# Pacing the weight stream: each 1 MB chunk of a decoder layer's weights waits for the chunk two ahead of it to land

## The chip, the cores and the metric

The kernel runs on the eight cores of one Trainium2 chip. The time is device microseconds (us) of the slowest core. Before the change it took 162.46 us, the median of two runs (161.86 to 163.07).

## The reference: what is computed

One post-norm decoder layer in fp32, 256 positions by 1024 channels:

```python
proj = jnp.einsum('bsd,de->bse', x, w_in[l])             # q | k | v | xr | gr, 512 columns each
attn = moba_attention(q, k, v)                           # one block of 256 keys: causal, ALiBi
xr   = causal_depthwise_conv(xr, conv_w[l], conv_b[l])
lru  = rg_lru(xr, ...) * jax.nn.gelu(gr)                 # linear recurrence over positions
mix  = jnp.einsum('bse,ed->bsd', jnp.concatenate([attn, lru], axis=-1), w_out[l])
x = layer_norm(DEEPNORM_ALPHA * x + mix, ln1_g[l], ln1_b[l])
h = jnp.square(jax.nn.relu(jnp.einsum('bsd,df->bsf', x, w_up[l]) + b_up[l]))
h = jnp.einsum('bsf,fd->bsd', h, w_down[l]) + b_down[l]
x = layer_norm(DEEPNORM_ALPHA * x + h, ln2_g[l], ln2_b[l])
```

The weights are `w_in` 1024x2560, `w_out` 1024x1024, `w_up` 1024x4096 and `w_down` 4096x1024, all fp32: 46 chunks of 1 MB.

## The kernel before, in words

**The split.** Each core finishes 32 of the 256 positions. It computes keys, values and the recurrence for all positions up to its own, and everything behind that for its own 32 rows. So each core reads all 46 MB of weights, and no core talks to another.

**The ring.** The weights come as 46 chunks, each 128 partitions by 2048 floats (8 KB in a partition). Chunk `n` goes to slot `n % RING` of the tile `ring`, which has 17 slots (L72, L153). The order is XR 0 and 1, K 2 and 3, Q 4 and 5, V 6 and 7, GR 8 and 9, OUT 10 to 13, UP 14 to 29, DN 30 to 45 (L49).

**The order of the transfers.** SyncE issues all of them, in one loop written out by hand (L188 to L202). In front of the loop stand chunk 0, the transposed input `xt` (1 MB), the small `rows` and the small `par` (L184 to L187). The gate weights follow chunk 1 (L202). Three waits are in the loop: chunk 15 (and so all behind it) waits until TensorE has read `rows`, which lies in slots 15 and 16 (L192); a chunk from 17 on waits until TensorE is done with the chunk that had its slot, 17 back (`used`, L160, waited for at L194); the last chunk goes as four pieces of 512, 256, 128 and 128 KB, with a semaphore each (L197). Behind the loop stand the wait for `y` and the transfer of the output (L203, L204).

**What landing means.** Each slot has a semaphore `slot_in`, and `arrived(n)` (L156) is the count that it has when chunk `n` has landed. TensorE waits for `arrived(n)` ahead of the first matmul with chunk `n`.

**TensorE's order.** Projections (`channels` L255, `own_rows` L298, `values` L319) with the gates, scores and attention between them, the mix (L372), the first layer norm, `up` (L389, one chunk per call), `down` (L404, half a chunk per call) and the second layer norm. The matmuls of L437 (`keep_busy`) work on the identity and on nothing else.

Of the kernel before, what the change touches and what calls it, by code (L numbers as in the profile page):

```python
# [39 lines left out]
LAST = [(0, QW // 2), (QW // 2, QW * 3 // 4), (QW * 3 // 4, QW)]  # L40
CHUNK = 2048
RING = 17
BLK = 64
WARM = {23: 3, 24: 3, 25: 3, 26: 3, 27: 6, 29: 3}
ALPHA = 2.0 ** 0.25
# [17 lines left out]
def hybrid_layer(nc, xt_d, w_in_d, w_out_d, w_up_d, w_dn_d, gate_d, par_d, rows_d, out_d):  # L63
    with ExitStack() as ctx:
        def sb(name, shape):
            return ctx.enter_context(nc.sbuf_tensor(name, shape, F32))

        def sem(name):
            return ctx.enter_context(nc.semaphore(name))


        ring = sb("ring", [P, RING, CHUNK])  # L72
        xt = sb("xt", [P, KT, SEQ])
        xq = sb("xq", [P, QW])
        par = sb("par", [P, N_PAR])

        rows = ring[0:G, RING - 2:, :].rearrange("p r c -> p (r c)")[:, 0:N_ROWS]
        ident = sb("ident", [P, P])
# [40 lines left out]

        slot_in = [sem(f"slot_in{n}") for n in range(RING)]  # L120
        last_in = [sem(f"last_in{n}") for n in range(1 + len(LAST))]
# [31 lines left out]
        def slot(n):  # L153
            return ring[:, n % RING, :]

        def arrived(n):  # L156

            return slot_in[n % RING], 16 * (n // RING + 1)

        def used(n):  # L160

            if n < K0:
                return xr_ok, 2 * (n - XR0 + 1)
            if n < Q0:
                return k_ok, 2 * (n - K0 + 1)
            if n < V0:
                return q_ok, 1
            if n < GR0:
                return v_ok, 2
            if n < OUT0:  # L170
                return gr_ok, 1
            if n < UP0:
                return mix_used, n - OUT0 + 1
            if n < DN0:
                return up_used, n - UP0 + 1
            return down_used, n - DN0 + 1
# [4 lines left out]
        @block.sync  # L181
        def _(sy):

            sy.dma_start(slot(0), w_in_d[0]).then_inc(slot_in[0], 16)  # L184
            sy.dma_start(xt[:, :, :], xt_d).then_inc(xt_in, 16)
            sy.dma_start(rows, rows_d).then_inc(rows_in, 16)
            sy.dma_start(par[:, :], par_d).then_inc(par_in, 16)  # L187
            for n in range(1, N_CHUNKS):  # L188
                src = (w_in_d[n] if n < OUT0 else w_out_d[n - OUT0] if n < UP0 else w_up_d[n - UP0] if n < DN0
                       else w_dn_d[n - DN0])  # L190
                if n == RING - 2:
                    sy.wait_ge(spread_ok, N_ROWS // 512)  # L192
                if n >= RING:
                    sy.wait_ge(*used(n - RING))  # L194
                if n == N_CHUNKS - 1:

                    for h, c in enumerate([slice(0, D)] + [slice(D + G * a, D + G * b) for a, b in LAST]):  # L197
                        sy.dma_start(slot(n)[:, c], src[:, c]).then_inc(last_in[h], 16)
                else:
                    sy.dma_start(slot(n), src).then_inc(slot_in[n % RING], 16)  # L200
                if n == 1:
                    sy.dma_start(gate_c, gate_d).then_inc(gate_in, 16)  # L202
            sy.wait_ge(y_ok, 1)  # L203
            sy.dma_start(out_d, y[:, :]).then_inc(out_done, 16)  # L204
            sy.wait_ge(out_done, 16)
# [3 lines left out]
        def _(pool):  # L209
# [23 lines left out]
            for h in range(2):  # L233
                r = slice(h * BLK, (h + 1) * BLK)
                if h == 1:
# [475 lines left out]
def _layouts(inp):  # L711
# [11 lines left out]
        "gates": np.ascontiguousarray(np.stack([np.asarray(inp["w_rg"])[0], np.asarray(inp["w_ig"])[0]])  # L723
                                      .reshape(2, JT, P, BLK).transpose(2, 0, 1, 3)),
        "par": np.ascontiguousarray(np.concatenate(
# [41 lines left out]
```

## Time and profile before

| | before |
|---|---|
| median of two runs | 162.46 us (161.86 to 163.07) |
| the profiled execution, its own time | 161.94 us |
| its span, first to last instruction, slowest core (core 5) | 160.2 us |
| spans of the eight cores | 157.8 to 160.2 us |
| TensorE busy with matmuls | 120.4 us (75%) |
| VectorE, ScalarE, GpSimd busy | 32.2, 29.6, 6.1 us |
| read from HBM by this core | 49.60 MB, 310 GB/s over the span |

The profile is of one execution. It gives busy times by engine and by line, the share of time in which the core's 16 DMA engines work and the rate at which they move bytes, the moments at which an instruction waited and for whom, and the chain of work that ended last. "Issue to landing" of a transfer runs from SyncE's issuing instruction (SPq in the rows) to the last of its semaphore increments. The 1.7 us between the span and the execution's own time lie around the first and last instruction.

### The profile page before, as it was taken

How to read it: one execution, taken by the hardware profiler on the slowest of the kernel's cores; microseconds unless marked ns; L12 is line 12 of the kernel's file. 1: busy time of each engine (PE TensorE's matmuls, PEld its weight loads, DVE VectorE, ACT ScalarE, POOL GpSimd, SP SyncE). 2: the span in 40 equal slices, each digit the busy share in tenths (PEclk: the TensorE clock that was granted, in tenths of full speed). 3: DMA queues.
4: the chain of work that ended last, by engine and by line, in shares of the span. 5: the costliest groups of instructions: out<-in, count | busy, mean ns of one | idle time of the engine just before them, and what ended most of it. 6: DMA issues, size and time to landing. Idle time of an engine off the chain costs nothing.

```text
span 160.2 us, 2081 instructions; the slowest of 8 cores (157.8 to 160.2 us)
## 1 busy us (share of the span) xinstructions
PE 120.4 (75%) x897; PEld 64.5 (40%) x897; DVE 32.2 (20%) x89; ACT 29.6 (18%) x56; POOL 6.1 (4%) x22
## 2 busy tenths in 40 slices
PE   0009999999999899999759994467725764778970
PEld 0007868658888643457322220013311211213440
DVE  0006009950002446603140120031000000000023
ACT  3000020240299752526110010000100000000000
POOL 7000520000000000000000000000000000000000
PEclk9999999987999999999987999555895555555697
DMA  4999999999999999999999999999999999999910
GB/s 127 223 309 309 344 340 331 346 350 335 333 346 346 329 352 348 350 327 329 350 329 337 331 286 323 344 348 321 301 342 354 356 317 366 329 344 334 269 63 33
DMA packets 7649, 49.87 MB, mean 311 GB/s; under 512 B 980, under 2 KB 1364, under 8 KB 1748
## 3 DMA queue, kind: packets, MB, share of 16 engines
q1 hardware_dynamic: 7640, 49.74, 93.6%
q8 instruction: 7, 0.11, 0.3%
q14 instruction: 2, 0.02, 0.0%
HBM read 49.60 MB, written 0.13 MB: 310 GB/s over the span
## 4 chain that ended last, share of the span: by engine, by line
PE 48%; DMA 44%; SPq 4%; DVE 2%; issue 1%; ACT 0%
DMA ring<-w_dn_dram 21%; PE bank L259 21%; DMA ring<-w_up_dram 17%; PE bank L325 9%; DMA xt<-xt_dram 7%; PE bank L417 4%; SPq L200 3%; PE bank L252 3%; PE bank L305 2%; PE bank L437 2%; PE bank L292 2%; PE bank L372 2%; PE bank L394 1%; PE bank L359 1%; PE bank L339 1%
## 5 line engine op out<-in xcount | busy, mean ns | idle before, releaser
L259 PE MATMUL bank<-xt,ring 128*128 128x256 f32 x128 | 33.3, 425 | 11.8 <-DMA xt<-xt_dram 11.8
L417 PE MATMUL bank<-ring,decay 128*32 128x256 f32 (+2 forms) x272 | 27.5, 541 | 13.2 <-DMA ring<-w_dn_dram 13.2
L259 PEld LDWEIGHTS bank<-xt,ring 128*128 128x128 f32 x128 | 27.4, 216 | 17.9 <-DMA xt<-xt_dram 11.8
L394 PE MATMUL bank<-ring,root 128*32 128x512 f32 x128 | 18.4, 710 | 5.5 <-DMA ring<-w_up_dram 4.9
L417 PEld LDWEIGHTS bank<-ring,decay 128*32 128x32 f32 x272 | 9.0, 142 | 28.7 <-DMA ring<-w_dn_dram 19.1
L325 PE MATMUL bank<-ring,xt 128*128 128x512 f32 x32 | 14.2, 595 | 0.0
L394 PEld LDWEIGHTS bank<-ring,root 128*32 128x32 f32 x128 | 3.7, 122 | 17.9 <-DMA ring<-w_up_dram 9.5
L680 DVE BATCH_NORM_STATS2 part_stats<-bank 128x6 f32<-128x256 f32 x1 | 0.4, 432 | 46.5 <-PE bank L417 46.5
L325 PEld LDWEIGHTS bank<-ring,xt 128*128 128x128 f32 x32 | 5.9, 191 | 7.1 <-issue 7.1
L534 ACT ACTIVATE dev<-neg_var,eps 128x1 f32<-128x1 f32 x1 | 0.3, 295 | 42.2 <-DVE neg_var L689 42.2
L532 ACT COPY decay<-bank 128x512 f32<-128x512 f32 x2 | 1.2, 585 | 30.9 <-PE bank L401 30.9
L668 DVE TENSOR_TENSOR gate_r<-bank,spread 128x512 f32<-128x512 f32 x2 | 1.4, 692 | 23.0 <-PE bank L394 23.0
L581 DVE SCALAR_TENSOR_TENSOR xc<-xrp,par,xc 128x256 f32<-128x256 f32 x12 | 5.8, 485 | 0.4
L437 PE MATMUL bank<-ident 128*128 128x128 f32 x21 | 5.0, 370 | 0.0
L252 PE MATMUL bank<-ring,spread_w 4*128 4x512 f32 x10 | 4.8, 608 | 0.0
L437 PEld LDWEIGHTS bank<-ident 128*128 128x128 f32 x21 | 3.0, 182 | 4.1 <-issue 4.1
L475 ACT COPY xrp<-bank 128x256 f32<-128x256 f32 x4 | 1.5, 372 | 14.8 <-PE bank L259 14.8
L597 DVE TENSOR_TENSOR gate_i<-gate_i,xc 128x1024 f32<-128x1024 f32 x1 | 1.2, 1224 | 13.4 <-ACT gate_i L490 13.4
L305 PE MATMUL bank<-ring,xt 128*32 128x128 f32 x128 | 3.9, 274 | 0.0
L305 PEld LDWEIGHTS bank<-ring,xt 128*32 128x32 f32 x128 | 3.4, 110 | 1.1 <-issue 1.1
L372 PE MATMUL bank<-ring,cat 128*32 128x256 f32 x64 | 3.7, 380 | 0.0
L292 PE MATMUL bank<-xc,gate_w 128*128 128x256 f32 x16 | 3.6, 379 | 0.0
(129 smaller groups left out, 80.5 us busy)
## 6 DMA issues: line engine op xcount, KB each, us to landing
ring<-w_up_dram SPq DMA_DIRECT2D x16, 1024.0 KB, 26.0
ring<-w_dn_dram SPq DMA_DIRECT2D x15, 1024.0 KB, 32.8
ring<-w_in_dram SPq DMA_DIRECT2D x10, 1024.0 KB, 22.2
ring<-w_out_dram SPq DMA_DIRECT2D x4, 1024.0 KB, 34.1
xt<-xt_dram SPq DMA_DIRECT2D x1, 1024.0 KB, 10.6
ring<-w_dn_dram SPq DMA_DIRECT2D x1, 512.0 KB, 30.9
prob<-gates_dram SPq DMA_DIRECT2D x1, 256.0 KB, 13.6
ring<-w_dn_dram SPq DMA_DIRECT2D x1, 256.0 KB, 29.0
```

The source lines that it names most:

```text
L200: sy.dma_start(slot(n), src).then_inc(slot_in[n % RING], 16)
L252: pe.matmul(bank[2 + n][:, :], spread_w[:, :], rows[:, 512 * n:512 * (n + 1)], start=True, stop=True).then_inc(spread_ok, 1)
L259: i = pe.matmul(dst, w[:, j % 2, k, :], xt[:, k, :], start=k == 0, stop=k == KT - 1)
L292: i = pe.matmul(bank[(0, 1, 6, 7)[j]][:, n * SEQ:(n + 1) * SEQ], gate_w[:, n, j, :], xc[:, j * SEQ:(j + 1) * SEQ], start=True, stop=True)
L305: i = pe.matmul(dst[g * OWN:(g + 1) * OWN, 0:P], xt[:, k, FIRST_OWN:], w[:, k % 4, g * P:(g + 1) * P], start=k == 0, stop=k == KT - 1)
L325: i = pe.matmul(bank[4 + s][:, :], xt[:, k, s * P:(s + 1) * P], w[:, k % 4, :], start=k == 0, stop=k == KT - 1)
L339: i = pe.matmul(bank[2 + n][g * OWN:(g + 1) * OWN, 0:SEQ], qt[:, h, :], kt[:, h // 2, :], start=True, stop=True)
L372: i = pe.matmul(bank[3][g * OWN:(g + 1) * OWN, 0:QW], cat[:, k, :], w[:, n % 2, g * QW:(g + 1) * QW], start=n == 0, stop=n == KT - 1)
L394: i = pe.matmul(bank[4 + u][g * OWN:(g + 1) * OWN, :], x1_t[:, k % 2, (k // 2) * OWN:(k // 2 + 1) * OWN], w[:, g, :], start=k == 0, stop=k ...
L417: i = pe.matmul(bank[1][g * OWN:(g + 1) * OWN, a:c], h_t[:, u, b, g0 * OWN:(g0 + 1) * OWN], w[:, G * a + g * (c - a):G * a + (g + 1) * (c ...
L437: pe.transpose(bank[7][:, 0:P], ident[:, :], ident[:, :])
L581: V.scalar_tensor_tensor(dst, xrp[:, j, t:t + SEQ], par[:, c:c + 1], bias_t[:, j, :] if t == 0 else dst, ALU.mult, ALU.add).then_inc(conv_ ...
```

## The change

A second wait is put ahead of each chunk from 2 on: SyncE issues chunk `n` only when chunk `n - 2` has landed. The wait for the slot stays where it was. Chunks 0 and 1, `xt`, `rows`, `par` and the gate weights are issued as before. For the last chunk the wait stands once, ahead of its four pieces. Nothing else changes: the order of the transfers, the tiles and the work of the other engines are as before.

```diff
 CHUNK = 2048
 RING = 17
+AHEAD, PACED = 2, 2
 BLK = 64
...
                 if n == RING - 2:
                     sy.wait_ge(spread_ok, N_ROWS // 512)
+                if n >= PACED:
+                    sy.wait_ge(*arrived(n - AHEAD))
                 if n >= RING:
                     sy.wait_ge(*used(n - RING))
```

## Rows read from the trace of the kernel before

**Rows 1.** The page: TensorE, DMA share and GB/s in 40 slices.
```profile
PE   0009999999999899999759994467725764778970
DMA  4999999999999999999999999999999999999910
GB/s 127 223 309 309 344 340 331 346 350 335 333 346 346 329 352 348 350 327 329 350 329 337 331 286 323 344 348 321 301 342 354 356 317 366 329 344 334 269 63 33
```

**Rows 2.** The chain that ended last: start us, us, what.
```profile
77.94 26.89 DMA ring<-w_up_dram
...
112.25 33.45 DMA ring<-w_dn_dram
...
154.15 1.05 PE bank L417 x32
```

**Rows 3.** Timeline of PE in the MLP: start us, us, operation, count, idle before.
```profile
82.91 11.28 PE L394 MATMUL bank<-ring,root 128*32 128x512 f32 x88 [0.46 <-ACT root L529]
...
98.98 1.09 PE L394 MATMUL bank<-ring,root 128*32 128x512 f32 x8 [2.05 <-DMA ring<-w_up_dram]
...
118.09 1.07 PE L417 MATMUL bank<-ring,decay 128*32 128x256 f32 x16 [2.27 <-DMA ring<-w_dn_dram]
...
142.19 1.93 PE L417 MATMUL bank<-ring,decay 128*32 128x256 f32 x16 [1.06 <-DMA ring<-w_dn_dram]
...
145.75 1.08 PE L417 MATMUL bank<-ring,decay 128*32 128x256 f32 x8 [0.79 <-DMA ring<-w_dn_dram]
```

**Rows 4.** SyncE's issues at L200: ns min/median/max, first and last start; then landing.
```profile
L200 SPq DMA_DIRECT2D ring<-w_up_dram x16: 327/328/4862, 23.9 to 77.9; - x16
L200 SPq DMA_DIRECT2D ring<-w_dn_dram x15: 327/2859/4500, 78.8 to 117.9; - x15
...
DMA to landing us min/median/max: 13.6/30.0/34.6
```

**Rows 5.** What SyncE waited for: us in total, times, longest us.
```profile
SPq L200 <- PE bank L394: 16.0, 9, 5.8
SPq L200 <- PE bank L325: 15.3, 1, 15.3
```

**Rows 6.** Windows of the stream: PE, PEld, DVE, ACT, POOL, clock, DMA share, GB/s.
```profile
20.00:80.00 60.00, 58.23 (x428) 39.55 (x426) 22.10 (x51) 25.45 (x47) 1.02 (x3) 0.97 1.00 340
80.00:150.00 70.00, 48.46 (x377) 15.15 (x377) 5.06 (x14) 2.01 (x6) 0.00 (x0) 0.67 1.00 332
```

**Rows 7.** The same windows where the stream runs out.
```profile
152.00:152.50 0.50, 0.50 (x6) 0.43 (x4) 0.00 (x0) 0.00 (x0) 0.00 (x0) 1.00 0.88 322
152.50:153.00 0.50, 0.50 (x10) 0.29 (x12) 0.00 (x0) 0.00 (x0) 0.00 (x0) 1.00 0.56 193
153.00:153.50 0.50, 0.50 (x16) 0.13 (x4) 0.00 (x0) 0.00 (x0) 0.00 (x0) 1.00 0.18 68
153.50:154.00 0.50, 0.50 (x7) 0.31 (x3) 0.00 (x0) 0.00 (x0) 0.00 (x0) 1.00 0.13 45
154.00:154.50 0.50, 0.50 (x10) 0.29 (x12) 0.00 (x0) 0.00 (x0) 0.00 (x0) 1.00 0.08 29
```

**Rows 8.** SyncE's timeline: start us, us, issue (the first load; the output).
```profile
0.81 0.38 SPq L184 DMA_DIRECT2D ring<-w_in_dram  x1
...
158.09 0.35 SPq L204 DMA_DIRECT2D out_dram<-y  x1
```

**Rows 9.** DMA in 40 slices of 0.055 us, 158 to 160.2 us; issue to landing.
```profile
DMA  0000000000000000168999873200000000000000
...
out_dram<-y SPq DMA_DIRECT2D x1, 128.0 KB, 1.7
```

**Rows 10.** DMA in 40 slices of 0.1 us, 1 to 5 us.
```profile
DMA  0000000009900007966539969938889995169397
```

**Rows 11.** The window 151.0 to 151.5 us on core 0, then on core 3.
```profile
151.00:151.50 0.50, 0.50 (x8) 0.49 (x5) 0.00 (x0) 0.00 (x0) 0.00 (x0) 0.81 1.03 379
...
151.00:151.50 0.50, 0.50 (x7) 0.18 (x9) 0.00 (x0) 0.00 (x0) 0.00 (x0) 1.00 1.06 395
```

## The prediction, made before the changed kernel was run

> **What bounds the kernel now.** I read the page first. TensorE is busy 75% of the span, but its digits fall to 4 and 5 from the middle on, while the DMA digits stand at 9 from the second slice to the end of the stream, at 286 to 366 GB/s once it runs [rows 1]. The chain of waits says the same: from 77.94 us on nearly all of it is two loads, the second of which lands at 112.25 + 33.45 = 145.7 us; behind the last piece come 1.05 us of matmuls [rows 2], the second norm and the output. The timeline shows where TensorE meets the stream: the up projection starts at 82.91 us with eleven chunks' matmuls in one piece, which had landed before; from about 98 us it waits for landings, with 1 to 2.3 us of idle time ahead of a chunk [rows 3]. From 118.09 to 145.75 us nine chunks go by, so the period is 27.66 / 9 = 3.07 us, and a chunk costs TensorE 1.9 us. So up to 98 us TensorE has slack against the stream, behind it none; and as the DMA engines are never idle before, every microsecond that the stream loses anywhere, its first chunks included, comes out at the end.
>
> **What the queue does now.** SyncE issues far ahead: a chunk lands in the median 30.0 us after its issue, which is about ten chunks of queue, and many issues take 3 us instead of 0.33, since the queue is full [rows 4]. Its waits on TensorE for a free slot [rows 5] are covered by that queue.
>
> **Does the added wait bite?** Yes, on every chunk from 2 to 45, 44 times. The new issue time is the landing of chunk n-2, two periods = 6.1 us ahead of the chunk's own landing; the old one was 30.0 us ahead. By that time the slot has long been free, so the slot wait never ends last again: the last up chunk is issued at 77.9 us now [rows 4] and would be issued about 20 us later. The slot waits of rows 5 go, and that is worth nothing, as they delayed only the queue's tail. Behind the waiting instruction stand only the later chunks, in an order that stays, and the output, needed at 158 us; the gate weights are issued ahead of the first new wait. GpSimd's queue issues no transfer. The order of the bytes is the same, so nothing that TensorE wants first comes earlier either: `xt` has chunk 0 alone ahead of it in both kernels. An added wait instruction costs SyncE a few hundredths of a microsecond, counted below.
>
> **The refill.** What changes is that an engine of the 16 can run dry. The refill time R runs from the slowest engine's last byte of chunk n-2 to the first byte of chunk n. It has three terms. The report: the output's last bytes move in slice 26 of 40, at 159.4 to 159.5 us, and its landing is at 158.09 + 1.7 = 159.8 [rows 8, 9]: 0.3 us. The wake: 0.05 us. Issue to first byte: 0.8 us for the output, whose first busy slice starts at 158.88 [rows 8, 9]; for chunk 0, issued at 0.81 us, a part of the engines starts at 1.9 us and the rest only at 2.5 [rows 8, 10], 1.1 and 1.7 us. So R is at least 1.15 us and at most 2.05 us. I take 1.3 us, near the output's, because the stream is warm and chunk 0 is the first transfer of all; the other end is kept for the range.
>
> **Who is idle.** The slowest engine is never idle: when it has finished chunk n-2 it still has n-1, 3.07 us, to do. How far the others are ahead is seen where the stream runs out. In the windows the DMA share is 0.88, 0.56, 0.18, 0.13 and 0.08 [rows 7]; what is missing to 1 is 0.06 + 0.22 + 0.41 + 0.43 + 0.32 (the last to 154.35 us) = 1.44 us. The average engine is thus 1.4 to 1.5 us ahead of the slowest, half a period, and the leads go from 0 to about a period. If they lie evenly in it, an engine is idle for what its lead exceeds 3.07 - R, on average R x R / (2 x 3.07): 0.28 us a chunk with R = 1.3, that is 9%.
>
> **Is there spare?** The DMA share of 1.00 means 16 engines with work, not 16 at full rate. The stream runs at 332 to 340 GB/s [rows 6], but when other cores ran out, cores 0 and 3 reached 379 and 395 GB/s with the same engines [rows 11]. So what limits the stream is shared between cores, and an engine that pauses leaves its part to the others. The spare is 1 - 340/395 = 14%. An idle share of 9% is below it: it is made up, by the slow engines, which are those that count.
>
> The Trainium skill, page "DMA: Bandwidth & Descriptors", section "Anatomy of one DMA", gives a fixed cost of about 2.0 us per DMA (fitted on the GpSimd path) and puts most of it behind the last byte. This trace has 1.7 us for a whole transfer of 128 KB, and 0.3 us behind its last byte. By the page's 2.0 us as R the idle share would be 21%, above the spare: the forecast would fall to the first rival.
>
> **The sum**, against the profiled execution's 161.94 us. Refill: at the low end 0 (all made up), at the high end 44 x 0.28 = 12.3 us (none). I take 1.5 us, 1% of the stream, near the low end: the idle share is below the spare, but a spare that 2.4% of swing in the rate [rows 6] already eats into will not cover every chunk. Drain: two engines or so work alone from 153 us to 154.3 [rows 7]. With the fast engines held back, no lead can exceed 3.07 - 1.3 = 1.8 us, and part of that last 1.4 us goes; low end 0, high end 1.4 us, I take 0.8. Last chunk: its four pieces are issued when chunk 43 lands, near 148.8 us; four issues of 0.33 to 0.6 us are out by 151, when chunk 44 is still moving: 0; if that cover is gone, up to 1 us. Everything else: 0. Total 161.94 + 1.5 - 0.8 = 162.6 us. The execution lies 0.5 us under the median of the runs, 162.46, so a median of the new kernel is 163.0 us, 0.3% above before.
>
> **Rivals.**
> - *The refill outgrows the spare; slower.* If issue to first byte in the running stream is like chunk 0's over its two groups of engines (1.1 and 1.7 us, say 1.5 in the mean), R is 1.85 to 1.9 us, and the idle share 0.58 / 3.07 = 18.7%, above the 14% of spare. The 4.7% that are left over are 0.145 us a chunk, x 44 = 6.4 us: 168.9 us. It decides from an unrecovered 0.075 us a chunk (3.3 us). For it: the groups of rows 10; against it: held engines are no longer 3 us ahead, so the even spread overstates the idle time.
> - *A calmer stream; faster.* If shorter queues also even out the cores and the engines, the rate of 80 to 150 us, 332 GB/s, may come up to the 340 of 20 to 80 us [rows 6]: 70 x 2.4% = 1.7 us. With the whole drain of 1.4 us it is 162.46 - 3.1 = 159.4 us, and a bit more makes it over 2%. For it: all eight cores reach the end between 157.8 and 160.2 us, so something shared sets it; against it: no row here shows that a long queue costs rate; the 340 and the 332 were both reached with one.
> - *The wait changes nothing at all*, 162.5 us: the stream is limited by what the cores share, and neither idle time nor drain moves. It can't be told from the forecast by the time, only by the DMA digits, and is counted with it.
>
> **Numbers.** Forecast with the third rival 0.70, first rival 0.22, second 0.08. A change of 2% of 162.46 is 3.2 us, about what a measurement of this kernel can tell from no change: below 159.2 us is faster, above 165.7 slower. The forecast lies within, with its own range of 160.8 to 165; of the first rival I put nearly all above 165.7, of the second half below 159.2, and a little of the forecast's tail on the slower side: faster 0.05, same 0.72, slower 0.23. The range reaches down to 160.3 and up to 168.0 us, which leaves out about the upper half of the first rival and the lower half of the second.
>
> **What would show it.** Right: issue to landing falls from 30 to about 6 us; every issue takes 0.33 us; SyncE's waits are on loads, with a total near 120 us; the DMA share falls from 1.00 to about 0.9 while GB/s stay at 330 to 340; the drain gets shorter; the period of TensorE's resumptions stays 3.07 us. Wrong: the rate falls under 325 GB/s between 20 and 150 us (first rival), or rises above 345 (second), or the digits show slots waited for again.

## The result, and the profile of the changed kernel

The change makes the kernel slower by 11%: a median of 181.12 us (178.65 to 182.21, 11 runs) against 162.21 us before (161.56 to 163.07, 10 runs), ratio 1.110, 95% interval 1.105 to 1.116. The prediction was 163.0 us with a range to 168.0: too low by 18 us, where a change of less than 2% was forecast. Executions in a slower state of the chip, in which cores show a lower granted clock, are in the medians but not in the ratio, so 1.110 is a little less than 181.12 / 162.21; it stands for 17.9 us. The profiled execution took 179.2 us, its span is 177.4 us (core 2; the eight cores 175.1 to 177.4).

The page of the changed kernel, as in rows 1 of before:

```profile
PE   0049999999998999976952922667574457469941
...
DMA  4999999888999999999999999999999899989920
GB/s 144 244 305 311 292 319 288 308 271 251 355 294 266 318 260 312 288 281 290 340 283 290 342 321 268 329 336 262 294 342 273 292 364 266 290 279 283 296 70 30
```

The DMA digits are nearly those of before. The GB/s are not: 251 to 364, falling and rising from slice to slice, where they were 286 to 366 [rows 1]. The windows (columns as in rows 6: busy times, clock, DMA share, GB/s) put numbers to it:

```profile
20.00:80.00 60.00, 57.74 (x427) 39.10 (x425) 22.89 (x54) 25.86 (x49) 0.53 (x2) 0.97 0.94 293
80.00:165.00 85.00, 51.85 (x374) 15.47 (x375) 4.27 (x10) 1.61 (x4) 0.00 (x0) 0.63 0.97 302
```

So 293 and 302 GB/s for 340 and 332 [rows 6], while the share of time in which the engines have work fell only from 1.00 to 0.94 and 0.97.

SyncE's issues (columns as in rows 4) and its waits (as in rows 5):

```profile
L203 SPq DMA_DIRECT2D ring<-w_up_dram x16: 327/328/328, 54.5 to 107.3; - x16
...
DMA to landing us min/median/max: 5.9/7.0/13.0
```
```profile
SPq L203 <- DMA ring<-w_up_dram: 49.1, 16, 3.8
SPq L203 <- DMA ring<-w_dn_dram: 40.0, 13, 4.2
SPq L203 <- DMA ring<-w_in_dram: 36.4, 10, 6.9
```

Every issue takes 0.33 us, the waits for TensorE's slots are gone, and a chunk lands 7.0 us after its issue instead of 30.0. The chain that ended last is now that loop and next to nothing else, from the third microsecond to the last landing:

```profile
114.41 6.27 DMA ring<-w_dn_dram
120.68 0.02 issue
120.69 7.34 DMA ring<-w_dn_dram
128.04 0.02 issue
128.05 6.21 DMA ring<-w_dn_dram
...
164.56 7.01 DMA ring<-w_dn_dram
171.57 0.04 issue
171.62 0.56 PE bank L420 x16
```

Each piece is one chunk's issue to landing, the next piece is the chunk two later: SyncE loses 0.02 us between them. In the down projection two periods are 6.2 to 7.8 us where they were 2 x 3.07 [rows 3]. TensorE's timeline has the landings in between:

```profile
125.37 1.94 PE L420 MATMUL bank<-ring,decay 128*32 128x256 f32 x16 [2.33 <-DMA ring<-w_dn_dram]
128.08 1.93 PE L420 MATMUL bank<-ring,decay 128*32 128x256 f32 x16 [0.78 <-DMA ring<-w_dn_dram]
...
160.08 1.08 PE L420 MATMUL bank<-ring,decay 128*32 128x256 f32 x8 [1.36 <-DMA ring<-w_dn_dram]
```

From 125.37 to 160.08 us ten chunks go by: 3.47 us a chunk, for 3.07 before. The chunk that let TensorE go on at 145.75 us before [rows 3] does so at 160.08 now. That is 14.3 of the 17.2 us by which the span grew; the other 2.9 us come in the three chunks behind it, the end of the last one late (the piece at 171.57 us).

### The profile page after: what moved, and what is told of

Same layout as the page of the kernel before. It is cut to its first block, busy times and chain, and to the rows that moved or that the text cites. A ratio compares the mean times of both kernels' runs of the same rounds, so it can differ in the third digit from the quotient of the medians.

```text
span 177.4 us, 2111 instructions; the slowest of 8 cores (175.1 to 177.4 us)
## 1 busy us (share of the span) xinstructions
PE 124.1 (70%) x897; PEld 64.7 (36%) x897; DVE 32.2 (18%) x89; ACT 29.6 (17%) x56; POOL 6.1 (3%) x22
## 4 chain that ended last, share of the span: by engine, by line
DMA 94%; SPq 1%; DVE 1%; PE 1%; issue 1%
DMA ring<-w_dn_dram 32%; DMA ring<-w_up_dram 31%; DMA ring<-w_in_dram 23%; DMA ring<-w_out_dram 9%; SPq L201 0%; PE bank L461 0%; PE bank L420 0%; SPq L188 0%; DVE y L700 0%; DVE part_stats L683 0%; SPq L186 0%; DVE kt L694 0%; SPq L185 0%; SPq L187 0%; DVE quarter L687 0%
## 5 line engine op out<-in xcount | busy, mean ns | idle before, releaser
L420 PE MATMUL bank<-ring,decay 128*32 128x256 f32 (+2 forms) x272 | 29.4, 569 | 18.6 <-DMA ring<-w_dn_dram 18.4
L262 PE MATMUL bank<-xt,ring 128*128 128x256 f32 x128 | 32.5, 418 | 11.5 <-DMA xt<-xt_dram 11.5
L262 PEld LDWEIGHTS bank<-xt,ring 128*128 128x128 f32 x128 | 26.8, 212 | 17.3 <-DMA xt<-xt_dram 11.5
L397 PE MATMUL bank<-ring,root 128*32 128x512 f32 x128 | 19.9, 741 | 13.9 <-DMA ring<-w_up_dram 13.4
```

Of the source, the lines that this page charges most:

```text
L262: i = pe.matmul(dst, w[:, j % 2, k, :], xt[:, k, :], start=k == 0, stop=k == KT - 1)
L397: i = pe.matmul(bank[4 + u][g * OWN:(g + 1) * OWN, :], x1_t[:, k % 2, (k // 2) * OWN:(k // 2 + 1) * OWN], w[:, g, :], start=k == 0, stop=k ...
L420: i = pe.matmul(bank[1][g * OWN:(g + 1) * OWN, a:c], h_t[:, u, b, g0 * OWN:(g0 + 1) * OWN], w[:, G * a + g * (c - a):G * a + (g + 1) * (c ...
```

## The experiments

Three theories went in. **Refill**: engines run dry because an issued chunk takes about a period to get moving, and only the transfers still "in hand" at the issue cover that time. **Alignment, or bytes in flight**: engines held close together, or 2 MB asked for instead of some 10 MB, are slower by themselves. **Cost of the wait**: the instruction itself costs SyncE time. Ratios below are against runs of the kernel before on the same chip.

**Three ahead, one ahead.**

```diff
-AHEAD, PACED = 2, 2
+AHEAD, PACED = 3, 3     # e1;   1, 2 in e2
```

> The wait is for the chunk three ahead instead of two. Theory A (refill): from the landing of a chunk to data of the newly issued one moving at full rate takes about 3.0 us (landing to issue 0.02, issue 0.33, then the rest of about 2.6 us until the first packets are through), one whole period of 3.07 us, so two chunks in hand leave no reserve; with three there are 6.1 us of cover, and the time goes back to that of the kernel before, 161.5 to 164 us. Theory B (alignment): engines that are held close together lose rate by themselves, whatever the refill; a window of 3 MB still holds them, so part of the 18 us stays, 166 to 173 us. Theory C (the wait costs SyncE time, 0.4 us each): 43 waits, about 179 us.

> Each chunk from 2 on waits for the chunk just ahead of it, so the queue is empty at every issue and issue to landing is the whole of a lone transfer. Theory A: refill 3.0 us and 8 packets an engine at 0.31 to 0.39 us, 2.5 to 3.1 us, so a period of 5.4 to 6.1 us; 44 x (2.3 to 3.0) = 101 to 132 us more than before, 263 to 295 us. By the refill of 1.3 us of the prediction the period would be 3.8 to 4.4 us and the time 195 to 220 us. Theory C: as many waits as with two ahead, so about 180 us.

Three ahead: 161.94 us, ratio 0.9985 (0.996 to 1.001). With 43 waits instead of 44 there is no loss, so the waits are free and the whole loss sits between two and three chunks. One ahead: 245.98 us in one run, between the 195 to 220 of the prediction's refill and the 263 to 295 expected, and it measures the refill alone, since the queue is empty at each issue. Its chain:

```profile
101.47 4.69 DMA ring<-w_up_dram
106.18 4.82 DMA ring<-w_up_dram
111.00 0.02 issue
111.02 4.91 DMA ring<-w_up_dram
...
135.70 5.01 DMA ring<-w_up_dram
```

Eight chunks from 101.47 to 140.71 us, 4.9 us each. The windows behind the issue at 101.47 us show where a lone chunk's time goes:

```profile
101.50:102.00 0.50, 0.50 (x4) 0.20 (x8) 0.00 (x0) 0.00 (x0) 0.00 (x0) 0.50 0.00 0
102.00:102.50 0.50, 0.50 (x8) 0.00 (x0) 0.00 (x0) 0.00 (x0) 0.00 (x0) 0.50 0.23 33
102.50:103.00 0.50, 0.50 (x8) 0.00 (x0) 0.00 (x0) 0.00 (x0) 0.00 (x0) 0.50 0.82 147
103.00:103.50 0.50, 0.44 (x4) 0.00 (x0) 0.00 (x0) 0.00 (x0) 0.00 (x0) 0.50 0.65 229
103.50:104.00 0.50, 0.00 (x0) 0.00 (x0) 0.00 (x0) 0.00 (x0) 0.00 (x0) 0.50 1.09 459
```

The third line matters most: the DMA share is already 0.82 while only 147 GB/s move. A packet here is 8 KB, one row of a chunk. 147 GB/s over 0.5 us are 9 packets that keep 0.82 of 16 engines busy, 0.73 us each; in the last line it is 28 packets of 0.31 us. So this chunk's first packets take more than twice as long as the later ones, and the digits show an engine as busy for all of that time. Two microseconds pass from the issue to the full rate. The last packets end near 105.9 us, 0.3 us before the landing at 106.16.

**Halves by partitions.** The same 2 MB in flight, refilled twice as often.

```diff
-                    sy.dma_start(slot(n), src).then_inc(slot_in[n % RING], 16)
+                    sy.dma_start(slot(n)[0:64], src[0:64]).then_inc(half_in[n % RING], 16)
+                    if n >= 2:                                       # e3 alone
+                        sy.wait_ge(*arrived_half(2 * n + 1 - 4))     # e3 alone
+                    sy.dma_start(slot(n)[64:P], src[64:P]).then_inc(slot_in[n % RING], 16)
```

Ahead of the first half stands, in e3 alone, the same wait for half `2 * n - 4`; TensorE waits for both halves of a chunk.

> Each chunk is loaded as two transfers of 64 partitions (the packets stay 8 KB, 4 per engine and half), and each half waits for the half four ahead: 2 MB in flight as with the change, but refilled twice as often, with 1.5 chunks = 4.6 us of cover instead of one. Theory A: cover exceeds the refill of 3.0 us, so most of the loss goes, 163 to 168 us. Theory B: the bytes in flight and so the alignment are the same or closer, 178 to 182 us. Theory C: 88 waits, about 197 us.

> The same halves without any wait for landings, the control of the run above. Theories A, B and C alike: 161 to 164 us, as before, unless the halves cost something themselves; whatever it is over 162 us is to be taken off the reading of the halves with four ahead.

All theories missed the control: 230.28 us without any wait, 226 GB/s over the stream. Halves of 64 partitions are slow by themselves. Against this control the paced halves take 230.61 us, ratios 1.418 and 1.415: no loss. They land 9.3 us after their issue, at 512 KB / 225 GB/s = 2.3 us a half, so 7 us of transfers are in hand at each issue, with 2 MB in flight as in the change. So 2 MB in flight are enough for 225 GB/s. That they would be enough for 330 is not shown: the change ran at 293 to 302 GB/s, and a limit there would be hidden behind the 226.

**The wait in the down projection alone, and in pairs and triples.**

```diff
-AHEAD, PACED = 2, 2
+AHEAD, PACED = 2, 30                               # e5
...
-                if n >= PACED:
+                if n >= PACED and n % 2 == 0:      # e6;  n % 3 == 2 in e12
```

> The wait for the chunk two ahead is there only from chunk 30 on (the 16 chunks of the down projection). The change costs 18.9 us over 44 waits, 0.43 us each, and the runs with three and with one ahead have put that on the refill. If each refill costs the same wherever it stands, the time is 162.2 + 16 x 0.43 = 169.1 us (167.5 to 171). If the loss belongs to the early part (the first transfers, the phase in which TensorE is busy with landed chunks), it is 162 to 165 us; if it belongs to the down projection, where TensorE waits for every chunk, 175 to 180 us.

> Only even chunks wait (for the chunk two ahead); each odd chunk is issued right behind the even one. At the moment of the issue there is one chunk in hand, as in the change, but 22 refills instead of 44. Refill: the time an engine runs dry depends on the cover at the issue, so half of the loss stays, 171 to 173 us. If the loss comes from the number of bytes in flight (2 MB in the change, 3 MB falling to 1 MB here, 2 MB in the mean), it stays near 178 to 181 us. If it comes from engines being held close together, less than half, 164 to 170 us, since they can drift apart over two chunks.

> Only every third chunk (2, 5, 8, ...: 15 of them) waits for the chunk two ahead, the two behind it are issued at once. With pairs 22 such refills cost 0.71 us each, more than the 0.43 us of the change, which I put on the engines' leads: they grow again while nothing holds them. Then a refill here costs 0.7 us again or a little more, 15 x 0.7 to 0.8 = 11 to 12 us, 172 to 174 us. If a refill costs 0.43 us wherever it stands (and pairs cost more for another reason), 168 us. If the mean of the bytes in flight counts, 162 to 168 us.

By the ratios, the 16 late waits cost 4.9% (168.78 us for 160.79), 0.49 us each, where the 44 of the change cost 0.41: the loss adds up wait by wait, and not in one stage. Pairs cost 9.1%, 14.7 us for 22 waits, 0.67 us each; triples 8.4%, 13.6 us for 15, 0.91 us each. Both came out above the refill theory's 171 to 173 and 172 to 174 us (176.49 and 175.37). TensorE's timeline in the pairs shows one reason:

```profile
91.81 1.06 PE L397 MATMUL bank<-ring,root 128*32 128x512 f32 x8 [0.81 <-DMA ring<-w_up_dram]
94.26 1.07 PE L397 MATMUL bank<-ring,root 128*32 128x512 f32 x8 [1.39 <-DMA ring<-w_up_dram]
99.32 1.94 PE L397 MATMUL bank<-ring,root 128*32 128x512 f32 x8 [3.99 <-DMA ring<-w_up_dram]
```

The second chunk of a pair lands 2.45 us behind the first (428 GB/s), the next one 5.06 us behind that. Where the timeline from 91 to 161 us shows such gaps, the first is 2.35 to 2.6 us and the second 3.7 to 5.1. The chunk that is to cover the refill is itself gone in 2.45 us, not in 3.07. That the engines' leads also grow again while nothing holds them is argued, not shown.

**Halves by columns**, as e3 and e4 but with `[:, 0:1024]` and `[:, 1024:]` of all 128 partitions.

> Each chunk as two transfers of all 128 partitions and 1024 columns (packets of 4 KB), each half waiting for the half four ahead: 2 MB in flight as in the change, 1.5 chunks = 4.6 us in hand at each issue. Against its control without waits: refill theory, a refill to full rate takes 2.2 to 3 us, below the 4.6 us of cover, so at most 3 us over the control, with a control at 162 us 162 to 165 us. Bytes in flight or alignment: the loss of 16 to 20 us stays over the control.

> The control of the run above: the same halves by columns, no wait for landings. 161 to 165 us if packets of 4 KB move as fast as those of 8 KB here. The halves by partitions took 230 us with and without waits, at 229 GB/s; if that came from the number of transfers and not from their 64 partitions, these halves would be at 225 to 235 us too.

The control takes 172.25 us (ratio 1.070), the paced halves 182.66 us (1.123): 5% over the control, where the refill theory allowed 3 us and the bytes in flight asked for 16 to 20. These halves land 7.1 us after their issue at 1.8 us a half, so some 5.3 us are in hand. In the table below 5.4 us cost next to nothing with chunks of 1 MB; here they do not suffice. So time in hand is not all that counts: the size and number of the transfers, or the 2 MB in flight, have a part that no run separates.

**The issue put off.** The satisfied wait is repeated, 0.03 to 0.04 us each.

```diff
-                    sy.wait_ge(*arrived(n - AHEAD))
+                    for _ in range(1 + 16):        # e9 (two ahead), e10 (three ahead)
+                        sy.wait_ge(*arrived(n - AHEAD))
```

48 more in e11, 96 in e13, 28 in e14, all three ahead.

> As the change, with the same satisfied wait 16 times more ahead of each issue, to put off the issue by about 1 us (the trace will show by how much; a wait more costs 0.06 us in the changed kernel). If the loss is the time for which engines run dry until the newly issued chunk moves, a delay d adds about d/2 to a period (two chunks share one loop of landing and issue): 44 x 0.5 = 22 us for 1 us, 195 to 206 us. If it is set by the bytes in flight, which stay 2 MB, or by engines being held together, the time stays at 179 to 183 us.

> The same delay of about 1 us with the wait three ahead (162 us without the delay). At the issue 6.1 - 1 = 5.1 us of transfers are in hand. By the refill theory that is a little above the 4.6 us of the halves by columns (9 us lost) and below the 6.1 us that cost nothing: 162 to 170 us. By bytes in flight (3 MB): 162 us. If the extra waits cost anything by themselves, about 43 us would be added.

> 48 satisfied waits more, about 3 us of delay, with the wait three ahead. At the issue 6.1 - 3 = 3.1 us are in hand, as much as in the change. Refill theory: the loss of the change comes back although the landing waited for is three chunks ahead, 178 to 186 us. Bytes in flight: 3 MB are asked for as in the run with three ahead, so 162 to 165 us.

> Three ahead, with 96 satisfied waits more ahead of each issue. 48 of them put the issue off by 1.5 us only (not 3), left 4.7 us of transfers in hand and cost 1.6%; 96 should put it off by about 3 us and leave 3.1 to 3.4 us in hand, a little less than the 3.5 us of the change. If what is in hand at the issue decides, whatever the number of the chunk waited for, the time is that of the change or a little over it: 178 to 186 us. If waiting three ahead protects by itself (the engines' leads may be a chunk longer), it is 165 to 172 us.

> Three ahead with 28 satisfied waits more, about 0.9 us of delay, which leaves 5.2 us in hand. With 0.5 us (5.6 us in hand) the kernel was 0.5% faster than before, its eight cores within 0.6 us of each other. If that gain is the shorter drain and the evener cores that come from holding the engines closer, without any of them running dry, it is there again: 160.5 to 162 us, ratio 0.990 to 1.000. If the refill begins to bite at this cover, 162 to 163.5 us, ratio above 1.000.

The delays came out at about half of what I had planned. The chain of e9 has them between a landing at 52.03 + 7.19 = 59.22 us and the issue at 59.78:

```profile
52.03 7.19 DMA ring<-w_out_dram
...
59.78 7.52 DMA ring<-w_up_dram
```

So 0.56 us of delay give 185.64 us, by the ratios 0.14 us a chunk more than the change. The refill theory asked for half the delay, 0.28, bytes in flight for nothing. The loss is clear of noise (1.142 to 1.154 against 1.105 to 1.116) and half as large as expected. Together the runs make a curve. "In hand" is what still has to move when a chunk is issued: issue to landing less one period, which is 1.049 MB over the rate of 20 us to the end of the stream (e2: its period of 4.9 us). It is partly a result itself: with two ahead and no delay it equals the period.

| run | ahead, waits more | issue to landing | period | in hand | median, ratio |
|---|---|---|---|---|---|
| e1 | 3, 0 | 9.3 us | 3.1 us | 6.2 us | 161.94, 0.9985 (0.996 to 1.001) |
| e10 | 3, 16 | 8.8 us | 3.1 us | 5.7 us | 161.40, 0.995 (0.992 to 0.9985) |
| e14 | 3, 28 | 8.6 us | 3.15 us | 5.4 us | 162.98, 1.003 (1.000 to 1.006) |
| e11 | 3, 48 | 8.0 us | 3.2 us | 4.8 us | 164.34, 1.016 (1.012 to 1.020) |
| the change | 2, 0 | 7.0 us | 3.5 us | 3.5 us | 181.12, 1.110 (1.105 to 1.116) |
| e13 | 3, 96 | 7.1 us | 3.6 us | 3.5 us | 181.34, 1.112 (1.107 to 1.118) |
| e9 | 2, 16 | 6.8 us | 3.7 us | 3.1 us | 185.64, 1.148 (1.142 to 1.154) |
| e2 | 1, 0 | 4.9 us | 4.9 us | 0 | 245.98, one run |

What speaks for the time in hand are the delays under an unchanged wait: with three ahead the ratio goes from 0.9985 and 0.995 to 1.003 and 1.016 as the delay grows from 0 to some 1.5 us (where SyncE still needs less than a period for a chunk), with two ahead from 1.110 to 1.148. The bytes asked for, 3 MB and 2 MB, do not change within either row. And engines held closer together than before, as in e1 and e10, are no slower for it. Above some 5.4 us the loss is nil, at 4.8 it begins, and between 4.8 and 3.5 it grows to 11%.

e13 looks like the deciding pair with the change (two and three ahead, equal time in hand, equal ratio), but it is not. Its waits for landings:

```profile
SPq L196 <- DMA ring<-w_in_dram: 10.4, 4, 4.0
SPq L196 <- DMA ring<-w_dn_dram: 2.1, 5, 0.7
SPq L196 <- DMA ring<-w_up_dram: 1.2, 3, 0.8
```

That is 13.7 us in 12 waits, against 36 to 49 us for each of these three loads in the change. SyncE needs 3.3 to 3.7 us for its 97 instructions and the issue (two issues stand at 88.34 and 91.67 us with no wait for a landing between them), more than the period of 3.07. So in e13 SyncE itself sets the pace, and that its time equals the change's follows from the number of repeats. That it makes no difference which chunk is waited for is not shown.

The small gain of e10 has an interval just below 1 (0.992 to 0.9985), and both neighbours in the table, e1 and e14, lack it. A possible source can be seen where its stream runs out (core 0; windows as in rows 7):

```profile
151.50:152.00 0.50, 0.50 (x7) 0.18 (x9) 0.00 (x0) 0.00 (x0) 0.00 (x0) 0.81 0.62 205
152.00:152.50 0.50, 0.50 (x16) 0.27 (x9) 0.00 (x0) 0.00 (x0) 0.00 (x0) 0.81 0.11 37
152.50:153.00 0.50, 0.50 (x24) 0.34 (x16) 0.00 (x0) 0.00 (x0) 0.00 (x0) 0.81 0.00 0
```

The engines end within half a microsecond or so, where a few of them worked on for 1.4 us before [rows 7], and its eight cores end within 0.6 us (157.7 to 158.3). But the profiled execution, 159.99 us, is the fastest of ten; in the other nine the cores end within 1.2 to 2.5 us. The gain is 0.5%, and with 12 more waits (e14) it is gone.

## Why the prediction was wrong, point by point

**The bound of the kernel before** was read rightly: each microsecond lost by the stream, early or late, came out at the end. The late waits show it: 16 of 44 waits cost 7.8 of 17.9 us.

**That the wait bites 44 times, that the slot waits go and are worth nothing**: as predicted. SyncE's own cost is nil, as e1 shows with 43 waits.

**The refill R is the step that failed: it ended at the first byte.** I took 1.3 us from the slowest engine's last byte to the new chunk's first, with 1.15 and 2.05 as bounds. For that stretch alone the value was about right: with one ahead the last packets end 0.3 us before the landing, the issue comes 0.02 us behind it, and the first packet starts between 0.75 and 1.0 us after the issue. What the sum put at nothing is the way from there to the full rate: the engines don't all start together, and their first packets take 0.73 us where later ones take 0.31. The full rate is there 2 us after the issue. What a refill costs is therefore 4.9 us for a lone chunk less the 2.45 us in which a chunk moves at full rate (the pairs), 2.5 us: twice my value, above my upper bound. The refill term of the sum, 1.5 us, came out as about 17.9. The output's transfer, which I leaned on as the warm one, was nearer in time but not in kind: its packets of 1 KB go the other way.

The Trainium skill's page "DMA: Bandwidth & Descriptors", section "Anatomy of one DMA", has about 2.0 us of fixed cost per DMA, fitted on the GpSimd path, and puts most of it behind the last byte. This trace has 2.5 us for a load of 1 MB issued by SyncE, nearer to the page's total than to my 1.3, but only 0.3 us of it stand behind the last packet.

**The idle share** followed from R by R x R / (2 x 3.07). With 2.5 us it is 1.02 us a chunk, 33%, far over the spare of 14%, and the same working gives 0.19 x 3.07 x 44 = 26 us: the first rival, and more than the 18.9 us that came. The first rival (slower, 168.9 us, chance 0.22) was thus nearest to the mechanism; its price was too low by two thirds for the same reason. That the formula overshoots with 2.5 us may have the reason that I had named, that held engines are no longer a period ahead; no run tests it.

**The spare is there, but it is not a saving account.** The second chunk of a pair moves at 428 GB/s, well over the 395 of rows 11. In the changed kernel it doesn't make up the idle time: 293 to 302 GB/s over the stream. The windows behind the issue at 114.41 us (landing at 120.68) have both:

```profile
114.41:115.91 1.50, 1.48 (x8) 0.20 (x8) 0.00 (x0) 0.00 (x0) 0.00 (x0) 0.50 1.01 399
115.91:117.31 1.40, 0.98 (x6) 0.50 (x2) 0.84 (x2) 0.00 (x0) 0.00 (x0) 0.50 1.00 199
```

399 GB/s while the chunk in hand lasts, then 199 at a "share" of 1.00 until the new one is under way, with 0.5 us (from 116.91) at a share of 0.29. Comparing two averages, an idle share and a spare, hid that the engines of a core can fall into the same hole together. It is not the only shape: from 120.69 to 124.41 us the share is 0.97 without such a hole, and only 266 GB/s move. How much of the loss is the hole itself and how much is that a chunk now ends with its slowest engine, since none may run ahead, no run separates.

**The drain**, the second term of the sum, can't be seen by itself in the changed kernel, whose last piece came late (171.57 us). Three ahead with a short delay (e10) has the shorter drain in its profiled execution and gains 0.0048 x 162.0 = 0.8 us, the size that I had put on it. Three ahead without the delay gains nothing that can be told from noise, so the agreement may be luck.

**The signs to look for**: issue to landing "about 6 us" was 7.0; issues of 0.33 us, right; waits on loads near 120 us, 126 in the three lines above and some 17 in smaller ones; GB/s at 330 to 340 and a period of 3.07 us, wrong, and the rate under 325 GB/s is what the text named as the sign of the first rival. The sum's last step was also off by a tenth: 162.6 and 0.5 make 163.1 us, not 163.0; nothing hangs on it.

## What to carry to other kernels

Count a window on a DMA stream in time, not only in transfers. As I read the runs, there must be in hand at an issue the refill (2.5 us here) and the lead of the fastest engine over the slowest. With chunks of 1 MB 5.4 us were enough and 3.5 us cost 11%; with halves of 512 KB by columns 5.3 us still cost 5%. Measure the refill with one run that keeps a single transfer in flight, and read GB/s beside the busy share, since an engine waiting for its first packet counts as busy. When a run is delayed on purpose, look whether the issuing engine has become the bound, as in e13. When a stream is the bound, average spare and average idle time can't be set against each other if the idle time falls on all engines at once.

## What the runs showed of the hardware that I had not expected

- Splitting each 1 MB load (128 partitions of 8 KB) into two of 64 partitions took the stream from 332 to 340 GB/s down to 226 GB/s and the kernel to 230.3 us (ratio 1.415), with or without pacing; one half took 2.3 us, hardly less than the 2.45 us of a whole chunk at full rate. By the DMA share of 1.02 over 20 to 200 us a packet of 8 KB took 16 x 1.02 x 8.19 KB / 226 GB/s = 0.59 us on its engine, for 0.39 us in the kernel before (1.00 and 340 GB/s). The page of that kernel shows how flat the rate is:

```profile
DMA  5999999999999999999999999999999999999980
GB/s 133 272 184 191 225 219 221 225 221 222 222 228 224 229 222 227 225 228 225 229 227 229 227 229 229 229 229 228 227 231 227 229 225 231 225 237 229 232 213 23
```

- Two halves by columns (packets of 4 KB instead of 8, and twice as many transfers) cost 7% (172.25 us) without any wait.
- A chunk of 1 MB can land 2.45 us behind the one before it with all eight cores running (428 GB/s), in the pairs, while the steady stream of the kernel before gives 332 to 340 GB/s.
